# A decoder layer on one core: the residual loaded in two parts, the first expert blocks reordered, and work lists of their own for the mixer's first block, middle, last block and tail

## The chip, the cores and the metric

The kernel runs on one core of one Trainium2 chip. The metric is the device time of one execution in microseconds (us), as the median of several runs. Names of engines as the profile has them: PE is the matrix engine (TensorE), PEld its weight load, DVE the VectorE, ACT the ScalarE, POOL the GpSimd, SP the SyncE, which only issues DMAs here. PEq, ACTq, SPq and so on are the engines' instruction queues.

## The reference

One layer over 2048 tokens of width 1024, batch 1. Cut to what matters:

```python
h = rms_norm(x, g_pre_mix) * (1 + sc1) + sh1
cv, cg, q, f, i, g = split(h @ w_in)              # 1024 -> 3072
y = concat([conv_module(cv, cg, ...), hgrn2(q, f, i, g, ...)]) @ w_out
x = x + gt1 * rms_norm(y, g_post_mix)             # this x is the "residual" below
h = rms_norm(x, g_pre_ffn) * (1 + sc2) + sh2
y = hier_moe(h, ...)    # best of 4 groups, best 2 of its 8 experts, SwiGLU 1024 -> 256 -> 1024
x = x + gt2 * rms_norm(y, g_post_ffn)
```

The six vectors sh1 to gt2 are the product of silu(c) with w_ada (1024 x 6144). hgrn2 is a gated linear recurrence over chunks of 64 tokens, four heads of 128. In the experts every token is gathered twice into blocks of 128 rows that belong to one expert each; the inputs here give 48 blocks.

## The kernel before

There are two programs in a row. The mixer works through the tokens in four blocks t = 0..3 of 512 tokens. A block is a projection (24 half pieces of w_in, `piece_half`, `project`), beside which DVE runs the causal convolution, and then a list of short steps (`steps(t)`), which PE, ACT and DVE each read from a list `ORDER` written by hand: layer norm of the convolution (`mean`, `var`), the recurrence tile by tile (`A` scores, `B` state sums, `O` outputs, `oT` transposed outputs), the output projection two tiles late (`y`), the router (`r`, `l`), and the preparation of the next block (`T`, `xsum`, `xnorm`, `raw`, `high`, `input`, `piece`). One list serves all four blocks and a tail t = 4: `present` drops what a block does not have. Only the first block has parts of the adaLN product: `ada` (PE multiplies two halves of w_ada for scale2; DVE sums two halves for gate1), `columns`, `rows`, `bias`, `row`, `mods` and `gains`. The engines are tied by counting semaphores, so each list is followed strictly in order, and a step whose input is late holds up all behind it.

POOL loads the parts of w_ada into the buffer `wo` and, when their last sum is done (`ada_summed` 7), w_out into the same buffer; no `y` step can run before that. The part for the DVE sums (pieces 4 and 5) are loaded after the PE rows are through (`ada_used` 2 and 3).

The second program is routing, experts, combine. Routing ranks the assignments; its last part builds one-hot tables (`at_row`, `at_blk`) on ACT and DVE and multiplies them on PE (L1403), from which the row numbers of the blocks come. The experts go block by block: PE turns a gathered block (`turn`, L1690), multiplies it in four quarters with gate and up weights (`hidden`, L1700 to L1702, `pgu`), turns the hidden block (`turn_hidden`, L1719) and multiplies by w_down (`down`, L1712); ACT and DVE split each weight quarter into a high part and a rest (`w_high` L1748, `w_rest` L1825). SP holds three slots of weights. For each expert r it runs `serve`: it announces that the weights of r+1 have landed, loads gate and up of r+3 once the slot is free, then the down weights, and announces the down weights of r+1. The announcements stand in the same queue as the loads (L1586, `announce`). POOL gathers input rows, and adds each finished block to y in DRAM with a scatter (`store`, L1651) that first waits for the scatter before it. Combine reads y back, norms it and adds the residual x1. That residual, 8 MB, was stored to DRAM by the mixer, and SP loads it with eight DMAs of 1 MB (`load_residual`, L1515) behind `serve` of the third last expert.

Of the kernel before, what the change touches and what calls it, by code (L numbers as in the profile page):

```python
# [13 lines left out]
P = 128  # L14
# [65 lines left out]
def mixer_phase(nc, ap, c):  # L80

    with ExitStack() as ctx:
# [15 lines left out]
        hT_high = sb("hT_high", [P, KD, T], F32R)  # L98
        hT, hT_rest = overlaid("hT", [P, KD, T])
# [135 lines left out]
        FIRST_WORK = ("ada", "columns", "rows", "bias", "mods", "gains", "row")  # L235
# [32 lines left out]
        def _(sp):  # L268
# [33 lines left out]
            load_ada(sp, 10)  # L302
            sp.wait_ge(ada_summed, 8)
# [84 lines left out]
        def _(pe):  # L388
# [202 lines left out]
            def gain_rows():  # L591
# [5 lines left out]
                for n in (2, 3):  # L597
                    pe.wait_ge(*taken[n])
# [4 lines left out]
                last.then_inc(row_done, 1)  # L603

            def bias_rows():

                pe.wait_ge(bias_ready, 1)
                nc.tensor.matmul(bank[3][:, 0:NR], c.ones[0:1, :], c.brow[0:1, :], start=True, stop=True).then_inc(row_done, 1)
                for n in range(4):
                    taken[n] = mod_ready, 2  # L610

            ORDER = [("ada", 0), ("y", 0, 0), ("T", 0), ("mean",), ("T", 1), ("y", 0, 1), ("T", 2), ("var",), ("T", 3),
# [5 lines left out]

            def steps(t):
                for kind, *at in ORDER:  # L620
# [31 lines left out]
        def _(act):  # L652
# [184 lines left out]
            def save_turned(t, i):  # L837
# [6 lines left out]
            ORDER = [("ln", 0), ("xsum", 0), ("xsum", 1), ("ln", 1), ("ln", 2), ("raw", 0), ("end", 0), ("exps", 0), ("xsum", 2),  # L844
                     ("raw", 1), ("sq", 0), ("sq", 1), ("sq", 2), ("xsum", 3), ("sq", 3), ("raw", 2), ("exps", 1),
                     ("end", 1), ("raw", 3), ("ln", 3), ("exps", 2), ("end", 2), ("var",), ("ysum", 0), ("exps", 3),
                     ("end", 3), ("gate",), ("row",), ("key", 0), ("x1sum", 0), ("ysum", 1), ("key", 1), ("rin", 0), ("osq", 0),
# [3 lines left out]
                     ("osq", 3), ("orstd", 3), ("rin", 3), ("split", 1), ("turned", 2), ("turned", 3)]  # L851

            def steps(t):
                for kind, *at in ORDER:
# [31 lines left out]
        def _(dve):  # L886
# [223 lines left out]

            ORDER = [("group",), ("xnorm", 0), ("scan", 0), ("xnorm", 1), ("diff", 0), ("raw", 0), ("late", 0), ("centre",), ("xnorm", 2),
                     ("raw", 1), ("head", 0), ("scan", 1), ("diff", 1), ("xnorm", 3), ("raw", 2), ("scan", 2),
                     ("head", 1), ("diff", 2), ("raw", 3), ("scan", 3), ("head", 2), ("diff", 3), ("scale",),
                     ("head", 3), ("ynorm", 0), ("ada", 0), ("ada", 1), ("mask", 0), ("state", 0, 0), ("place", 0),
                     ("x1norm", 0), ("expert",), ("state", 0, 1), ("mods",), ("ynorm", 1), ("mask", 1), ("osave", 0),
                     ("state", 1, 0), ("oms", 0), ("gateo", 0), ("state", 1, 1), ("logit", 0), ("osave", 1),
                     ("x1norm", 1), ("last",), ("gains",), ("mask", 2), ("state", 2, 0), ("input", 0), ("place", 1),
                     ("oms", 1), ("input", 1), ("gateo", 1), ("input", 2), ("logit", 1), ("state", 2, 1), ("ynorm", 2),
                     ("osave", 2), ("rest", 0), ("x1norm", 2), ("mask", 3), ("oms", 2), ("input", 3), ("gateo", 2),
                     ("place", 2), ("state", 3, 0), ("ynorm", 3), ("osave", 3), ("logit", 2), ("x1norm", 3),  # L1120
                     ("oms", 3), ("state", 3, 1), ("gateo", 3), ("logit", 3), ("place", 3), ("rest", 1), ("late", 1)]

            def steps(t):
                for kind, *at in ORDER:
# [4 lines left out]
                    elif kind in FIRST_WORK:  # L1129
                        {"ada": lambda half: ada_sums(2, (half,)), "mods": modulation, "gains": gains}[kind](*at)  # L1130
# [27 lines left out]
            def gains():  # L1158
# [6 lines left out]
                for k in range(KD):  # L1165
                    mod_chain.step(V.tensor_scalar(c.wroute[:, k, :], c.wroute[:, k, :], c.scale2[:, k:k + 1], None, ALU.mult))
                dve.wait_ge(row_done, 4)
# [103 lines left out]

EARLY, LATE = slice(0, NTILES - 2), slice(NTILES - 2, NTILES)


def routing_stage(nc, ap, c):

    with ExitStack() as ctx:
# [4 lines left out]
        GROUP = 8  # L1282
# [60 lines left out]
    def route_scalar(act):  # L1343
# [21 lines left out]
        def rows_of(q):  # L1365
            part = slice(GROUP * q, GROUP * q + GROUP)
            for n in range(GROUP * q, GROUP * q + GROUP):
                last = A(at_row[:, n], lane[:], ACT.Abs, scale=-1.0, bias=parts[:, 0, n:n + 1])
            last.then_inc(route_act_step, 1)
            act.wait_ge(route_act_step, q)  # L1370
            A(at_row[:, part], at_row[:, part], ACT.Relu, scale=-1.0, bias=c.ones[:, 0:1]).then_inc(table_ready, 1)

        act.wait_ge(row_ready, 1)
        rows_of(2)
        place(0)
        place(1)
        place(2)
# [753 lines left out]
```

## Time and profile before

| | us |
|---|---|
| median of 3 runs | 1707.41 (1701.94 to 1713.5) |
| the profiled execution | 1703.3 |
| its span | 1701.5 |
| mixer, up to about | 1100 |
| routing, up to the first expert matmul | 1141 |
| expert blocks and the last scatter, up to about | 1656.5 |
| combine, up to the end | 1701.5 |

The span is from the first to the last instruction; 1.8 us lie around it. Times in the timeline are microseconds from the start of the span. Mean granted TensorE clock 0.953 of full speed.

### The profile page before, as it was taken

Reading aid. Unit: us, or ns where it says so; the run is one execution under the profiler, and the core shown is the slowest. Engines: PE = TensorE matmul, PEld = TensorE weight load, DVE = VectorE, ACT = ScalarE, POOL = GpSimd, SP = SyncE. Lnnn points to the kernel's source line nnn. Section 1 sums busy time; section 2 is a strip of 40 time slices with the busy share of each in tenths; the row PEclk is TensorE's granted clock in tenths of the full one; section 3 lists DMA queues with packets and bytes.
Section 4 is the critical chain, followed back from the end, with each engine's and each line's share of the span. In section 5 each row is a group of like instructions: output and inputs, shape, how many; then the busy total and the mean of one; then the engine's idle time right before and its main releaser. Section 6 shows DMA issues by size and latency. Waiting matters only on the chain. (4 is left out here: it accounts for less than half of the span.)

```text
span 1701.5 us, 23730 instructions
## 1 busy us (share of the span) xinstructions
PE 1541.9 (91%) x7341; PEld 1135.9 (67%) x7342; DVE 1234.0 (73%) x1949; ACT 875.1 (51%) x1534; POOL 374.0 (22%) x395
## 2 busy tenths in 40 slices
PE   2699978999999999999999999848999999999954
PEld 2588936688956788855889665436776777677731
DVE  4589766469895589885598964477788878887727
ACT  2322372333374423474324353346888778887726
POOL 1000000100001100001000011124676667666620
PEclk9999986999999999999999998859999999999986
DMA  9342343223333333332332343268999988889879
GB/s 329 122 149 89 110 167 130 75 75 99 100 102 97 99 100 97 114 100 75 87 99 75 124 125 112 75 232 271 348 303 276 337 247 242 228 235 328 248 243 385
DMA packets 200419, 291.24 MB, mean 171 GB/s; under 512 B 10558, under 2 KB 158171, under 8 KB 200346
## 3 DMA queue, kind: packets, MB, share of 16 engines
q1 hardware_dynamic: 170720, 197.15, 34.0%
q0 software_dynamic: 29360, 92.99, 19.9%
q8 instruction: 44, 0.72, 0.2%
q14 instruction: 29, 0.24, 0.0%
q10 hardware_dynamic: 266, 0.14, 0.0%
HBM read 240.42 MB, written 59.26 MB: 176 GB/s over the span
## 5 line engine op out<-in xcount | busy, mean ns | idle before, releaser
L952 DVE SCALAR_TENSOR_TENSOR cv<-late_rows,taps,cv 128x512 f32<-128x512 f32 x480 | 321.8, 746 | 0.1
L1825 DVE TENSOR_TENSOR w_rest<-wgu,w_high 128x1024 fp32r<-128x1024 f32 x192 | 234.4, 1223 | 96.1 <-ACT w_high L1748 94.1
L1748 ACT ACTIVATE w_high<-wgu 128x1024 fp32r x192 | 201.9, 1054 | 104.5 <-PE pgu L1702 92.5
L495 PE MATMUL bank<-wo,yT 128*128 128x512 f32 x512 | 227.9, 602 | 2.5 <-ACT hT L671 2.5
L466 PE MATMUL bank<-hT_high,tiles_operand 128*128 128x512 f32 x512 | 201.2, 393 | 9.8 <-DVE hT_operand L925 8.5
L467 PE MATMUL bank<-hT_operand,tiles_operand 128*128 128x512 f32 x512 | 200.5, 392 | 0.0
L468 PE MATMUL bank<-hT_high,win_operand 128*128 128x512 f32 x512 | 200.3, 391 | 0.0
L495 PEld LDWEIGHTS bank<-wo,yT 128*128 128x128 f32 x512 | 97.2, 193 | 118.8 <-issue 118.8
L1712 PE MATMUL py<-wd,hTe 128*128 x384 | 172.6, 592 | 0.9 <-ACT yb L1775 0.9
L1700 PE MATMUL pgu<-w_high,x_high 128*128 128x512 f32 x384 | 157.8, 411 | 0.0
L1701 PE MATMUL pgu<-w_rest,x_high 128*128 128x512 f32 x384 | 153.0, 398 | 0.0
L1702 PE MATMUL pgu<-w_high,x_rest 128*128 128x512 f32 x384 | 151.4, 394 | 0.0
L475 PE MATMUL bank<-tiles_operand,hT_high 128*128 128x256 f32 x512 | 145.8, 285 | 0.0
L476 PE MATMUL bank<-win_operand,hT_high 128*128 128x256 f32 x512 | 145.5, 284 | 0.0
L477 PE MATMUL bank<-tiles_operand,hT_operand 128*128 128x256 f32 x512 | 145.4, 284 | 0.0
L930 DVE TENSOR_TENSOR win_operand<-win,tiles_operand 128x2048 fp32r<-128x2048 f32 x48 | 109.8, 2288 | 42.9 <-ACT tiles_operand L693 42.9
L1712 PEld LDWEIGHTS py<-wd,hTe 128*128 128x128 f32 x384 | 72.5, 189 | 73.8 <-issue 70.2
L1651 POOL DMA_INDIRECT y_dram<-yb,places x48 | 93.3, 1945 | 112.6 <-DMA y_dram<-yb,places 66.4
L466 PEld LDWEIGHTS bank<-hT_high,tiles_operand 128*128 128x128 f32 x512 | 96.8, 189 | 30.9 <-issue 10.3
L468 PEld LDWEIGHTS bank<-hT_high,win_operand 128*128 128x128 f32 x512 | 96.8, 189 | 20.3
L467 PEld LDWEIGHTS bank<-hT_operand,tiles_operand 128*128 128x128 f32 x512 | 96.9, 189 | 20.0
L309 POOL DMA_DIRECT2D tiles<-x_in x16 | 8.7, 549 | 414.1 <-PE bank L477 404.4
(366 smaller groups left out, 2841.6 us busy)
## 6 DMA issues: line engine op xcount, KB each, us to landing
win<-w_in_in SPq DMA_DIRECT2D x64, 512.0 KB, 5.1
wgu<-w_gate_in SPq DMA_DIRECT2D x32, 1024.0 KB, 7.1
wgu<-w_up_in SPq DMA_DIRECT2D x32, 1024.0 KB, 12.1
wd<-w_down_in SPq DMA_DIRECT2D x32, 1024.0 KB, 11.4
win<-w_in_in SPq DMA_DIRECT2D x16, 1024.0 KB, 5.0
wo<-w_ada_in POOLq DMA_DIRECT2D x6, 2048.0 KB, 9.5
y_dram<-zeros POOLq DMA_DIRECT2D x17, 512.0 KB, 5.8
tiles<-x_in POOLq DMA_DIRECT2D x16, 512.0 KB, 6.2
```

The source lines that it names most:

```text
L466: nc.tensor.matmul(out[:], high[:, k, cols], hT_high[:, k, :], start=(k == 0), stop=False)
L467: nc.tensor.matmul(out[:], high[:, k, cols], hT_rest[:, k, :], start=False, stop=False)
L468: last = nc.tensor.matmul(out[:], rest[:, k, cols], hT_high[:, k, :], start=False, stop=(k == KD - 1))
L475: nc.tensor.matmul(to, hT_high[:, k, tok], high[:, k, :], start=(k == 0), stop=False)
L495: last = nc.tensor.matmul(out[:], yT[:, w % 2, k, :], wo[:, k, half * 512:(half + 1) * 512], start=(k == 0), stop=(k == KD - 1))
L952: ins = V.scalar_tensor_tensor(out=cv[:, j], in0=u[:, j, w:w + T], scalar=tap, in1=cv[:, j], op0=ALU.mult, op1=ALU.add)
L1700: nc.tensor.matmul(pgu[s][:], x_high[:, k, :], w_high[:, k, :], start=(k == 0), stop=False)
L1701: nc.tensor.matmul(pgu[s][:], x_high[:, k, :], w_rest[:, k, :], start=False, stop=False)
L1702: last = nc.tensor.matmul(pgu[s][:], x_rest[:, k, :], w_high[:, k, :], start=False, stop=(k == KD - 1))
L1712: last = nc.tensor.matmul(py[half][:], hT[:, k, :], c.wd[:, bass.ds(slot, 1), k, half * 512:(half + 1) * 512].rearrange("p a n -> p (a n)" ...
L1748: A(w_high[:, QK * q:QK * q + QK, :], c.wgu[:, bass.ds(slot, 1), QK * q:QK * q + QK, :].rearrange("p a k n -> p (a k) n"), ACT.Copy).then_ ...
L1825: V.tensor_tensor(w_rest[:, part, :], c.wgu[:, bass.ds(slot, 1), part, :].rearrange("p a k n -> p (a k) n"), w_high[:, part, :].bitcast(F3 ...
```

## The change

Three things are changed.

First, mixer lists. Each engine's `ORDER` becomes four: `FIRST` (t = 0), `MIDDLE`, `FINAL` (t = 3) and `TAIL`. MIDDLE and FINAL hold the same steps in the same order as before, with those left out that were dropped anyway. TAIL differs on DVE alone: the two `logit` steps stand behind `x1norm 1` and `last`. FIRST is a new order. On it the `bias` copy on DVE becomes a step of its own (`bcopy`), so that bank 3 has its own release count.

Second, the residual. Four of the eight loads (rows of tiles 0 to 7) go into a new tile `x1_early`, which lies over the two operand buffers of the mixer's projection (`hT_high`, `hT_operand`); SP issues them after the last projection, between two late w_ada loads. The other four follow `serve(0)` (one), `serve(1)` (one) and `serve(2)` (two).

Third, routing and first expert blocks. In the tables ACT and DVE alternate row and block tables, and PE takes them in five groups; ACT loads the table set of Silu at the end of routing. PE puts the second `turn` in the middle of the first block's quarters, and `turn_hidden(0)` behind `hidden(1)`; one round is taken out of its loop. On ACT and DVE some steps of block 1 change places.

```diff
-            ORDER = [("ada", 0), ("y", 0, 0), ("T", 0), ("mean",), ("T", 1), ("y", 0, 1), ("T", 2), ("var",), ("T", 3),
...
+            FIRST = [("mean",), ("ada", 0), ("ada", 1), ("T", 0), ("var",), ("A", 0), ("T", 1), ("B", 0), ("O", 0), ("T", 2),
...
             def steps(t):
-                for kind, *at in ORDER:
+                for kind, *at in FIRST if t == 0 else TAIL if t == NB else FINAL if t == NB - 1 else MIDDLE:
...
             sp.wait_ge(proj_ready, NB * AU)
             load_ada(sp, 10)
+            for s in x1_stored:
+                sp.wait_ge(s, 16 * EARLY_ROWS // 2)
+            load_residual(sp, ap, c, range(EARLY_ROWS // 2))
             sp.wait_ge(ada_summed, 8)
...
-        for i, (q, tables, rows) in enumerate(((2, 4, 1), (0, 4, 2), (1, 4, 3), (3, 6, 3))):
+        for first, past, tables, rows in ((0, 8, 1, 2), (8, 16, 2, 3), (NEAR, 24, 4, 3), (16, NEAR, 4, 4), (24, NA, 5, 4)):
...
         sp.wait_ge(c.routed, 4)
+        late_pairs = {0: (4,), 1: (5,), 2: (6, 7)}
         for s in range(WSLOTS):
             serve(s, s, 1)
+            load_residual(sp, ap, c, late_pairs[s])
         with sp.Fori(1, ROUNDS) as g:
             for s in range(WSLOTS):
                 serve(g * WSLOTS + s, s, g + 1)
         for r in range(ROUNDS * WSLOTS, NE):
             serve(r, r % WSLOTS, r // WSLOTS + 1)
-            if r == NE - WSLOTS:
-                load_residual(sp, ap, c, range(NTILES // 2))
...
         turn(0, 0, 1)
+        pe.wait_ge(c.routed, 4)
+        hidden(0, 0, (0, 1))
         turn(1, 1, 1)
-        pe.wait_ge(c.routed, 4)
-        hidden(0, 0)
+        hidden(0, 0, (2, 3))
         pe.sem_inc(y_ready, 1)
+        turn(2, 0, 2)
+        hidden(1, 1)
         turn_hidden(0)
+        down(0)
+        turn_hidden(1)
+        turn(3, 1, 2)
+        hidden(2, 0)
+        down(1)
+        turn_hidden(2)
         n_rounds = load_rounds(pe)
-        with pe.Fori(0, n_rounds) as q:
+        with pe.Fori(1, n_rounds) as q:
```

PE in the first block of the mixer, from the end of the projection, before: `wo,cols` are the w_ada rows, `pS<-cv` and `pO<-late_rows` the mean and variance, `ident,win` a turned tile of the next block, `ones,tiles` the columns.

```order
L412 MATMUL bank<-wo,cols 1x512 x8
L405 MATMUL bank<-ident,win 128x128 x8
L519 MATMUL pS<-cv,ones 128x512 x4
L405 MATMUL bank<-ident,win 128x128 x16
L526 MATMUL pO<-late_rows,ones 128x512 x4
L405 MATMUL bank<-ident,win 128x128 x8
L412 MATMUL bank<-wo,cols 1x512 x8
L540 MATMUL pS<-heads_buf 128x128 x4
```

The same place now:

```order
L521 MATMUL pS<-cv,ones 128x512 x4
L414 MATMUL bank<-wo,cols 1x512 x16
L407 MATMUL bank<-ident,win 128x128 x8
L528 MATMUL pO<-late_rows,ones 128x512 x4
L542 MATMUL pS<-heads_buf 128x128 x4
L547 MATMUL pT<-ident,heads_buf 128x128 x4
L407 MATMUL bank<-ident,win 128x128 x8
```

Both w_ada rows now stand directly behind the mean, and three of the four turned tiles behind the first scores.

SP behind the first load into a freed weight slot, now (before, the row with `x_all` was not there, and eight such loads stood near the end of the queue):

```order
L1592 DMA wgu<-w_gate_in 128x8x256
L1593 DMA wgu<-w_up_in 128x8x256
L1577 DMA x_all<-x_dram 128x2x1024
L1643 TENSOR_LOAD rank_expert
L1643 ISA x2
```

A residual load now stands between the weights of one expert and the announcement for the next.

## Rows read from the trace of the kernel before

**Rows 1.** The page: granted clock and DMA share (tenths), 40 slices of 42.5 us.

```profile
PEclk9999986999999999999999998859999999999986
DMA  9342343223333333332332343268999988889879
```

**Rows 2.** Stretches: us, busy us of PE, PEld, DVE, ACT, POOL, clock, DMA share, GB/s.

```profile
216.20:326.70 110.50, 92.92 (x377) 55.05 (x376) 69.04 (x139) 50.20 (x104) 5.93 (x8) 0.83 0.36 129
1200.00:1611.00 411.00, 410.83 (x1719) 289.05 (x1718) 328.87 (x493) 330.98 (x533) 269.06 (x243) 1.00 0.91 278
```

**Rows 3.** Timeline, PE, first block: start, us, what, idle before and releaser.

```profile
233.69 1.94 PE L405 MATMUL bank<-ident,win 128*128 128x128 f32 x8 [4.96 <-ACT hT L671]
241.21 7.03 PE L412 MATMUL bank<-wo,cols 128*1 128x512 f32 x16
253.57 2.08 PE L540 MATMUL pS<-heads_buf 128*128 128x128 f32 x8 [5.33 <-DVE heads_buf L1026]
263.75 3.57 PE L418 MATMUL bank<-ones,grow 1*128 1x1 f32 x16 [3.48 <-DVEq L910]
293.10 8.67 PE L495 MATMUL bank<-wo,yT 128*128 128x512 f32 x16
304.54 14.00 PE L495 MATMUL bank<-wo,yT 128*128 128x512 f32 x32
```

**Rows 4.** Timeline, POOL and DVE, first block: w_ada and w_out loads, DVE sums.

```profile
248.53 0.74 POOL L201 DMA_DIRECT2D wo<-w_ada_in  x1 [23.87 <-PE bank L412]
263.99 0.88 POOL L380 DMA_DIRECT2D wo<-w_out_in  x1 [14.71 <-DVEq L910]
...
258.39 5.25 DVE L906 SCALAR_TENSOR_TENSOR tiles<-wo,cols,tiles 128x1024 f32<-128x1024 f32 x4 [0.25 <-DVE tiles L906]
```

**Rows 5.** Timeline, routing and first expert blocks: ACT, then PE.

```profile
1121.41 2.43 ACT L1368 ACTIVATE at_row<-lane,parts 128x128 bf16<-128x128 bf16 x8
1149.74 1.28 ACT L1768 ACT_TABLE_LOAD   x1
1181.36 2.00 ACT L1748 ACTIVATE w_high<-wgu 128x1024 fp32r x2 [5.61 <-PE pgu L1702]
...
1140.41 1.12 PE L1690 MATMUL pt<-ident,xg 128*128 128x128 f32 x4 [3.08 <-DVE x_raw L1834]
1151.94 0.44 PE L1719 MATMUL ph<-ident,hh 128*128 128x128 f32 x2 [2.71 <-DVE hh L1844]
1186.65 0.44 PE L1719 MATMUL ph<-ident,hh 128*128 128x128 f32 x2 [1.93 <-DVE hh L1844]
```

**Rows 6.** SP: its waits from 1160 to 1183, then its issues (timeline).

```profile
SPq L1586 <- DMA wd<-w_down_in: 5.5, 1, 5.5
...
1169.20 6.11 SPq L1536 DMA_DIRECT2D wd<-w_down_in  x2
...
1224.50 6.07 SPq L1531 DMA_DIRECT2D wgu<-w_up_in  x1
1611.03 8.01 SPq L1515 DMA_DIRECT2D x_all<-x_dram  x7
1619.08 4.09 SPq L1515 DMA_DIRECT2D late_rows<-x_dram  x1
```

**Rows 7.** Timeline, the last blocks: ACT, then PE.

```profile
1623.48 2.00 ACT L1748 ACTIVATE w_high<-wgu 128x1024 fp32r x2 [11.97 <-SPq L1586]
...
1616.73 3.59 PE L1712 MATMUL py<-wd,hTe 128*128 x8
1628.76 0.69 PE L1719 MATMUL ph<-ident,hh 128*128 128x128 f32 x2 [8.44 <-DVE hh L1844]
1637.24 3.59 PE L1712 MATMUL py<-wd,hTe 128*128 x8
```

**Rows 8.** Timeline of POOL: two of the last three scatters.

```profile
1632.34 1.65 POOL L1651 DMA_INDIRECT y_dram<-yb,places  x1 [10.93 <-ACT yb L1775]
1642.53 1.59 POOL L1651 DMA_INDIRECT y_dram<-yb,places  x1 [6.22 <-DMA y_dram<-yb,places]
```

More of the change, by code:

```diff
@@ L234, in mixer_phase @@
         NEXT_WORK = ("T", "piece", "xsum", "raw", "high", "split", "xnorm", "input", "rest")
-        FIRST_WORK = ("ada", "columns", "rows", "bias", "mods", "gains", "row")
+        FIRST_WORK = ("ada", "columns", "rows", "bias", "mods", "gains", "row", "bcopy")
         LAST_WORK = ("late", "last", "group", "expert")
@@ L1108, in gate_outputs @@
                 last.then_inc(o_gated, 1)
[L1111 to L1121, printed above, removed]
@@ L1123, in steps @@
+            TAIL = [("group",), ("ynorm", 0), ("x1norm", 0), ("expert",), ("ynorm", 1), ("x1norm", 1), ("last",), ("logit", 0), ("logit", 1)]
             def steps(t):
-                for kind, *at in ORDER:
+                for kind, *at in FIRST if t == 0 else TAIL if t == NB else FINAL if t == NB - 1 else MIDDLE:
                     if not present(kind, at, t):
@@ L1363, in place, with distances @@
             A(at_blk[:, part, 0], at_blk[:, part, 0], ACT.Copy, scale=here[:]).then_inc(table_ready, 1)
[L1365 to L1371, printed above, removed]
+        def distances(first, last):
+            for n in range(first, last):
+                ins = A(at_row[:, n], lane[:], ACT.Abs, scale=-1.0, bias=parts[:, 0, n:n + 1])
+            ins.then_inc(route_act_step, 1)
         act.wait_ge(row_ready, 1)
-        rows_of(2)
+        distances(NEAR, NEAR + 8)
         place(0)
+        distances(NEAR + 8, NA)
         place(1)
+        act.wait_ge(route_act_step, 3)
+        A(at_row[:, NEAR:NA], at_row[:, NEAR:NA], ACT.Relu, scale=-1.0, bias=c.ones[:, 0:1]).then_inc(table_ready, 1)
         place(2)
-        rows_of(3)
         place(3)
+        act.preload_act_table_set("silu_and_others")
         act.wait_ge(weight_psum, 1)
@@ L1450, in route_vector @@
             V.tensor_tensor(at_blk[:, part, 1], at_blk[:, part, 0], bc(turn_of[:, part], TAB), ALU.mult).then_inc(equal_ready, 1)
[L1451 to L1454 removed]
+            if q < 2:
+                row_table(GROUP * q, GROUP * q + GROUP)
+        row_table(16, NEAR)
         L(V.tensor_scalar(counted[:], padded[:], 1.0 / P, None, ALU.mult))
@@ L1513, in load_residual @@
     for n in parts:
-        rows = c.x1_all[:, 2 * n:2 * n + 2] if n < NTILES // 2 - 1 else c.late_rows[:, 0:2 * D].rearrange("p (t n) -> p t n", t=2)
+        if 2 * n < EARLY_ROWS:
+            rows = c.x1_early[:, 2 * n:2 * n + 2]
+        elif n < NTILES // 2 - 1:
+            rows = c.x1_all[:, 2 * n - EARLY_ROWS:2 * n - EARLY_ROWS + 2]
+        else:
+            rows = c.late_rows[:, 0:2 * D].rearrange("p (t n) -> p t n", t=2)
         eng.dma_start(rows, ap["x1"][2 * n * P:(2 * n + 2) * P, :]
@@ L1691, in turn, with hidden @@
                 last.then_inc(x_turned, 1)
-        def hidden(b, s):
-            for q in range(NQ):
+        def hidden(b, s, quarters=range(NQ)):
+            for q in quarters:
                 pe.wait_ge(w_rest_ready, 4 * b + q + 2)
```

110 lines of the change are left out of this document (85 added, 25 removed), and 15 rows, old and new, of tables (FINAL, FIRST, MIDDLE, ORDER).

## The prediction

> **What bounds the kernel now.** I read the page's slices first: PE is the engine to follow, and the reader is to see where its clock drops, since the clock falls after PE has stood idle. Counted from one, it does so in slices 6 and 7 (8 and 6 tenths of full speed), in slices 25 to 27 and in the last two [rows 1]. The table of stretches says the same in numbers. From 1200 to 1611 us PE is busy 410.8 of 411 us at full clock, so nothing there can be gained but by less PE work, and the change removes none [rows 2]. From 216.2 to 326.7, the short steps of the mixer's first block, it is busy 92.9 of 110.5 us at a mean clock of 0.83. With two levels (1.2 and 2.4 GHz) that is 110.5 x 0.17 x 2 = 37.6 us at the lower one, of which 17.6 can be the idle time: about 20 us of work went at half speed.
>
> Then the timeline of PE, where each wait stands with its releaser. In the first block PE waits 4.96 us for a turned tile, 5.33 for the scores' inputs and 3.48 for the sums of gate1 (released by DVE, L910) before it can do the columns; the first output projection starts at 293.10 [rows 3]. The last of these comes from a chain over four engines: PE ends its second w_ada row (7.03 us from 241.21), POOL issues the load of the last gate1 piece at 248.53, DVE waits for it and ends at 263.64, POOL then issues w_out at 263.99 [rows 3, 4].
>
> In the experts there are three stalls. At the start PE waits 3.08 and 2.71 us, the second one behind an ACT table load of 1.28. At block 4 ACT idles 5.61 us before the weights of that block (1181.36) and PE 1.93 at 1186.65 [rows 5]; the waits of the SP queue show why: it stood 5.5 us for down weights (L1586) issued at 1169.20, and the announcement that block 4's gate and up weights have landed stands behind that [rows 6]. Near the end SP spends 12.1 us, 1611.03 to 1623.17, on issuing the eight residual loads [rows 6], ACT waits 11.97 us for the announcement behind them, PE 8.44 us [rows 7]. After that only three scatters and the combine are left, and the scatters follow PE [rows 8].
>
> **The change part by part.**
>
> Mixer, first block. I replayed the new order by hand with the durations of the rows. The mean (eight rows of 128x512, half as long as a w_ada row's sixteen, 3.6 us) and both w_ada rows (2 x 7.03) now run back to back from 216.3 and end at 234.0 instead of 248.2. So POOL issues the last gate1 piece 14 us earlier. DVE's two sums (5.25 us for four steps [rows 4], so some 10 for both) now stand around the last decayed head, so A 0 starts near 245 instead of 253.57, and the sums end near 250 instead of 263.6; w_out is issued then and lands long before it is read. The columns (twice 3.57 at half clock [rows 3]) end near 264, against 270.9. From there to the first `y` I count B 1, T 3, O 1, A 2, oT 0, B 2, rows, O 2, oT 1: some 18 us of PE work of the lengths that the same steps have in the timeline, and 3 for waits on DVE, whose list now has the masks and states between them: 285. Then bias and A 3 (1.7) and four `y` halves, two of which took 14.00 at full clock, and 8.67 against 7.0 for one that began at the lower [rows 3]: 28 + 1.7 + 1.7 puts B 3 at 316.4. Before, this stood at 326.7, the end of the stretch. Gain 10 to 10.5; I take 10.5. Ends: all idle time and half speed gone, -27.6 (17.6 and half of the 20); or nothing gained and one new wait like the largest there, +5.3.
>
> MIDDLE and FINAL keep their order, DVE's `logit` in the tail is moved behind two steps and PE has work besides: 0. The four early residual loads (4.2 MB) lie on DMA engines that are busy 2 to 4 tenths in slices 24 to 26 [rows 1]. At the mean 278 GB/s of the expert stretch they take 15 us [rows 2], and what is queued behind them on SP, the last w_ada piece, is read at the end of a list that took 110 us in the first block: 0. If this cover were gone it would cost 15.
>
> Routing. ACT builds 12 row tables instead of 16, at 2.43 / 8 = 0.30 us each [rows 5]: 1.2 less. DVE gets four more and ends later, and index_ready is then set by both. Between -1.2 and +1.2, I take -0.3.
>
> First expert blocks. The first quarters no longer stand behind the second `turn` (most of the 3.08), the second turned hidden block no longer behind a wait of 2.71, and the table load of 1.28 goes to an idle stretch of ACT. As some of this is one chain I take 4.0 for the start of block 2; ends 1.3 and 7.
>
> ScalarE: Activation LUTs, section "What ACT_TABLE_LOAD costs", a page of the Trainium skill, has a switch at about 1283 ns plus 1380 ns of drain. The row shows 1.28 with the next ACTIVATE directly behind it and no drain before it; by the page the term would be 1.4 us larger.
>
> The late residual loads give it back. Pairs 6 and 7 are issued in front of the announcement for block 4: seven loads took 8.01 us at the end, 1.14 each, so 2.3 [rows 6]. The down weights of expert 3, for which SP already stands, have pairs 4 and 5 ahead of them; 1 MB takes 3.8 us at 278 GB/s [rows 2] and about half of one is not yet through: 1.7. Together +4.0, and the gain of 4.0 is lost at block 4. Ends 0 (an idle queue) and 4 x 6.07 = 24.3, the longest issue in the trace [rows 6]; I am near the lower end, as the queue held one load then, not four.
>
> End of the experts. `down` goes from 1616.73 to 1637.24 [rows 7], 20.5 us for one block. PE did 1719 matmuls in 411 us [rows 2], at 42 a block that is 10.04 us. With no loads in front of the announcement 20.5 - 10.0 = 10.5 us go: the 8.44 of waiting and 2 of half clock. What is late next are the scatters: 10.2 us from one to the next under the residual's traffic [rows 8]. They now have no such traffic, so they follow. Ends: 0 if they don't follow, 12 if SP's whole time goes.
>
> Sum: -10.5 - 0.3 - 4.0 + 4.0 - 10.5 = -21.3. The profiled execution took 1703.3 us (span 1701.5 and 1.8 around it): 1682.0. The median of the runs shown, 1707.41, lies 4.1 above the profiled one; on that scale it is 1686.
>
> **The rivals.**
>
> 1. The first block gains little. For: DVE's first gate1 sum now stands ahead of the last head, and it waits for a w_ada piece that was never on the path; a slow landing holds A 0 and all behind it. Against: the piece is issued 9 us before. If A 0 starts where it did, only the columns and `y` chain gains, some 2 us: 1686 + 8.5 = 1694.5.
>
> 2. DMA becomes the bound of the expert stage. For: its share is 0.91 over 411 us and 8 to 9 tenths in slices 29 to 37 [rows 1, 2], and 4.2 MB are moved there from the end. Against: PE lost 0.2 us in that stretch. Price: the full 15.1 us in place of the 4.0: 1697.
>
> DMA: Bandwidth & Descriptors, section "Queues, rings and completion order", a page of the Trainium skill, says that each DMA engine goes round the queues packet by packet. By that POOL's gathers and scatters slow down beside SP's residual loads too, though another queue issues them. This is the rule that speaks against the change, and it is how this rival would work.
>
> 3. Slower: SP's queue. Should each of the four late loads hold SP as long as the longest issue, 6.07 us [rows 6], the announcements in blocks 2 to 4 come 24.3 us late, PE stands cold (+2), and the sum is -21.3 - 4.0 + 26.3 = +1.0: 1708.4. It decides from 5.8 us an issue on. Against: the mean of the seven loads was 1.14, with the queue filling up behind them.
>
> 4. More gain: the first block gives 16 and the start of the experts keeps its 4: 1686 - 5.5 - 4 = 1676.5.
>
> **How the numbers follow.** Forecast 0.56, rivals 0.16, 0.11, 0.04 and 0.13. A measurement of this kernel can tell about 1% from no change. 1% is 17 us, so faster means below 1690.3. The forecast with its own spread of 6 us gives 0.44 of its 0.56, rival 4 0.13, rival 1 0.05, rival 2 0.02: 0.64. Slower by 1% needs rival 3 and more: 0.03. The rest, 0.33, is within 1%. The range goes from 1674 (rival 4) to 1699 (rivals 1 and 2 inside, 3 outside).
>
> **What would show it.** Right: in the first block the w_ada rows ending near 234, w_out issued near 250, the first `y` near 285, B 3 near 316; the expert loop's stall at block 4 still there; no wait of ACT for L1586's successor near the end; the step from `down` to `down` 10.0 us up to the last block. Wrong: PE idle inside 1200 to 1600 (rival 2), long issue times of the four loads with x_all or late_rows (rival 3), A 0 not earlier than 250 (rival 1), scatters that end less than 8 us earlier against PE's last block.

## The result, and the profile after

The changed kernel takes 1693.57 us (median of 9 runs, 1691.11 to 1700.88), the kernel before 1705.16 in the runs beside it. The ratio is 0.9949, with a 95% interval of 0.9926 to 0.9972: 8.7 us less, where 21.3 were forecast. The time lies in the range that was stated, but 12.6 us of the gain did not come. The profiled execution took 1693.1 us (span 1691.3, 10.2 under the span before).

The first block, in the stretch up to its last B step and in PE's timeline:

```profile
216.20:314.90 98.70, 88.18 (x381) 50.98 (x379) 66.38 (x133) 49.49 (x102) 5.93 (x8) 0.91 0.40 144
```

```profile
233.50 0.59 PE L414 MATMUL bank<-wo,cols 128*1 128x512 f32 x1
244.90 1.74 PE L542 MATMUL pS<-heads_buf 128*128 128x128 f32 x8 [3.87 <-DVE heads_buf L1053]
260.37 1.95 PE L441 MATMUL bank<-ones,tiles 128*128 128x1 f32 x16
284.04 1.02 PE L497 MATMUL bank<-wo,yT 128*128 128x512 f32 x2
307.80 7.13 PE L497 MATMUL bank<-wo,yT 128*128 128x512 f32 x16 [1.13 <-DVEq L1222]
314.87 0.82 PE L559 MATMUL pD<-heads_buf,scr 64*128 64x128 f32 x5
```

POOL issues w_out at 250.36:

```profile
250.36 0.89 POOL L382 DMA_DIRECT2D wo<-w_out_in  x1 [15.22 <-DVEq L937]
```

These answer to [rows 2 to 4]. Every mark lies within 2 us of the forecast one, and B 3 starts at 314.87 where it started at 326.67: 11.8 us are won, and the mean clock rose from 0.83 to 0.91.

They are not there when the mixer ends. The output projections of all blocks, as one line of the trace, with the starts of the first and the last of them; first before, then after:

```profile
L495 PE MATMUL bank<-wo,yT x512: 590/592/1220, 293.1 to 1085.9; 128*128 128x512 f32 x171
```

```profile
L497 PE MATMUL bank<-wo,yT x512: 590/592/697, 284.0 to 1083.4; 128*128 128x512 f32 x171
```

The last one starts 2.5 us earlier, so 9.3 of the 11.8 are lost in blocks 1 to 3. PE did not wait more there: the page's groups of the projection show longer matmuls (first before, then after; mean in ns behind the busy time):

```profile
L467 PE MATMUL bank<-hT_operand,tiles_operand 128*128 128x512 f32 x512 | 200.5, 392 | 0.0
```

```profile
L469 PE MATMUL bank<-hT_operand,tiles_operand 128*128 128x512 f32 x512 | 203.6, 398 | 0.0
```

As the ends of matmuls overlap, the better measure is the step from start to start. Between 100 and 110 us, in block 0 and far from anything that the change orders anew, PE does nothing but such matmuls. The first and the last in that window, of 46 before and of 44 after (`hT_high` and `hT_operand` together are the hT of the text, `win_operand` and `tiles_operand` the pieces of w_in; all are of type fp32r):

```profile
99.77 0.39 PE L466 MATMUL bank<-hT_high,tiles_operand 128*128 128x512 f32 x1
...
109.97 0.39 PE L466 MATMUL bank<-hT_high,tiles_operand 128*128 128x512 f32 x1
```

```profile
99.69 0.39 PE L469 MATMUL bank<-hT_operand,tiles_operand 128*128 128x512 f32 x1
...
109.77 0.40 PE L470 MATMUL bank<-hT_high,win_operand 128*128 128x512 f32 x1
```

That is 10.20 / 45 = 226.7 ns before and 10.08 / 43 = 234.4 after. There are 3 x 512 of them, 384 in each block. 7.7 ns on each of the 1152 in blocks 1 to 3 makes 8.9 of the 9.3 us. In block 0 the slower step cost little: the last of its 384 matmuls starts at 155.1 before and at 155.5 after.

In the experts, ACT's and PE's waits around block 4, the late residual loads on SP, and the stretches that show what PE lost:

```profile
1178.54 2.00 ACT L1819 ACTIVATE w_high<-wgu 128x1024 fp32r x2 [7.69 <-SPq L1648]
1200.43 2.01 ACT L1819 ACTIVATE w_high<-wgu 128x1024 fp32r x2 [3.67 <-SPq L1648]
1212.45 2.00 ACT L1819 ACTIVATE w_high<-wgu 128x1024 fp32r x2 [4.11 <-SPq L1648]
...
1183.82 0.59 PE L1781 MATMUL ph<-ident,hh 128*128 128x128 f32 x2 [4.01 <-DVE hh L1915]
1192.06 3.59 PE L1774 MATMUL py<-wd,hTe 128*128 x8
1217.73 0.44 PE L1781 MATMUL ph<-ident,hh 128*128 128x128 f32 x2 [1.74 <-DVE hh L1915]
```

```profile
1142.32 1.02 SPq L1577 DMA_DIRECT2D x_all<-x_dram  x1
1151.37 2.31 SPq L1577 DMA_DIRECT2D x_all<-x_dram  x1
1176.85 0.37 SPq L1577 DMA_DIRECT2D x_all<-x_dram  x1
1177.26 0.47 SPq L1577 DMA_DIRECT2D late_rows<-x_dram  x1
1182.69 5.69 SPq L1598 DMA_DIRECT2D wd<-w_down_in  x1
```

```profile
1200.00:1611.00 411.00, 407.27 (x1697) 285.30 (x1697) 325.77 (x489) 329.11 (x530) 260.54 (x241) 1.00 0.91 276
```

The stall at block 4 is still there and longer: 7.69 us on ACT for 5.61, 4.01 on PE for 1.93 [rows 5]. PE's busy time between 1200 and 1611, 410.8 us before [rows 2], has holes of 3.7 us. The announcements behind the first late one (L1648) came late as well: ACT waits 3.67 and 4.11 us for two of them, and PE 1.74 us behind the second. The four issues cost SP 4.2 us, not the 24 of rival 3.

The end is as forecast. ACT doesn't wait there, and the step from `down` to `down` is 9.15 us (1618.39 to 1627.54) where it was 20.5 [rows 7]:

```profile
1618.39 3.59 PE L1774 MATMUL py<-wd,hTe 128*128 x8
1627.54 3.59 PE L1774 MATMUL py<-wd,hTe 128*128 x8
1632.26 3.69 PE L1774 MATMUL py<-wd,hTe 128*128 x8 [0.90 <-ACT yb L1846]
```

```profile
1632.84 1.59 POOL L1713 DMA_INDIRECT y_dram<-yb,places  x1 [2.96 <-DMA y_dram<-yb,places]
1640.10 1.57 POOL L1713 DMA_INDIRECT y_dram<-yb,places  x1 [5.46 <-DMA y_dram<-yb,places]
```

The last scatters stand 7.3 us apart and no longer 10.2 [rows 8].

The budget of the two profiled executions. The marks are the start of B 3, of the last output projection, of the first `turn`, of the last but two `down`, and the end:

| stretch | before | after | difference | forecast |
|---|---|---|---|---|
| up to B 3 | 326.67 | 314.87 | -11.8 | -10.5 |
| to the last output projection | 759.2 | 768.5 | +9.3 | 0 |
| to the first turn (1133.44; 1130.02) | 47.5 | 46.6 | -0.9 | -0.3 |
| to down at 1616.73; 1618.39 | 483.3 | 488.4 | +5.1 | 0 (-4.0 + 4.0) |
| to the end | 84.8 | 72.9 | -11.9 | -10.5 |
| sum | 1701.5 | 1691.3 | -10.2 | -21.3 |

Two rows failed: the second and the fourth. The second compares with a lucky execution: of the ten profiled kernels here whose projection has the fast step, the kernel before has the shortest stretch from B 3 to the last output projection, 759.2 us; the other nine lie between 762.3 and 769.3. The longer step, 8.9 us of the 9.3, does not hang on that.

### The profile page after: what moved, and what is told of

Same layout as the page of the kernel before. It is cut to its first block and busy times, and to the rows that moved or that the text cites. A ratio compares the mean times of both kernels' runs of the same rounds, so it can differ in the third digit from the quotient of the medians.

```text
span 1691.3 us, 23716 instructions
## 1 busy us (share of the span) xinstructions
PE 1543.5 (91%) x7340; PEld 1130.4 (67%) x7342; DVE 1233.8 (73%) x1950; ACT 873.8 (52%) x1529; POOL 367.2 (22%) x395
## 5 line engine op out<-in xcount | busy, mean ns | idle before, releaser
L497 PE MATMUL bank<-wo,yT 128*128 128x512 f32 x512 | 224.2, 594 | 3.6 <-ACT hT L683 2.5
L957 DVE TENSOR_TENSOR win_operand<-win,tiles_operand 128x2048 fp32r<-128x2048 f32 x48 | 109.8, 2287 | 52.8 <-ACT tiles_operand L705 52.6
L468 PEld LDWEIGHTS bank<-hT_high,tiles_operand 128*128 128x128 f32 x512 | 97.0, 189 | 33.6 <-issue 10.3
L1713 POOL DMA_INDIRECT y_dram<-yb,places x48 | 90.1, 1877 | 113.9 <-DMA y_dram<-yb,places 59.8
```

Source lines behind the costliest of these rows:

```text
L468: nc.tensor.matmul(out[:], high[:, k, cols], hT_high[:, k, :], start=(k == 0), stop=False)
L497: last = nc.tensor.matmul(out[:], yT[:, w % 2, k, :], wo[:, k, half * 512:(half + 1) * 512], start=(k == 0), stop=(k == KD - 1))
```

## Experiment 1: where hT lies

The lists of blocks 1 and 2 are those of before but for steps that were absent there anyway, yet their matmuls are slower, in block 0 too. What else changed is the place of hT in SBUF. So that x1_early can lie over it, the diff allocates hT_high and hT_operand ahead of the mixer's small tensors. These take 2048 + 256 + 1152 + 160 + 512 + 64 + 3 x 4096 = 16480 bytes per partition (sizes rounded up to 32), and hT moves down by so much: hT_high from 46208 to 29728, hT_operand from 62592 to 46112. The w_in pieces, the other operand of the projection, stay at 78976 and 103552.

I first thought of alignment to 64 bytes. One kernel shifts hT by 32 bytes in the kernel before, one puts hT exactly where the changed kernel has it, one shifts it back by 32 in the changed kernel.

In before_shift32:

```diff
+        sb("pad0", [P, 8])
         hT_high = sb("hT_high", [P, KD, T], F32R)
         hT, hT_rest = overlaid("hT", [P, KD, T])
+        sb("pad1", [P, 8])
```

In before_hT_first:

```diff
...
+            c.hT_high = mb("hT_high", [P, KD, T], F32R)
+            with nc.sbuf_tensor("hT", [P, KD, T], F32) as c.hT:
+                pass
+            c.hT_rest = mb("hT_operand", [P, KD, T], F32R)
             c.restart = mb("restart", [P, T])
```

In after_shift32:

```diff
+        sb("pad0", [P, 8])
         with ExitStack() as projected:
...
             c.scoreT = mb("scoreT", [P, 2, DC])
+            mb("pad1", [P, 8])
...
+            eb("pad2", [P, 8])
```

> The kernel before with hT_high and hT_operand 32 bytes further in SBUF (an unused tile of 32 bytes ahead of them and one behind, so that all other operands of TensorE keep their place modulo 64). In the changed kernel every 512-column matmul of the projection starts 232 to 234 ns after the one before, against 227.5 in the kernel before, in all four blocks; 1536 of them make about 9 us, the size of what the gain of the first block loses by the end of the mixer. Theory P (placement): what counts is that hT lies at a multiple of 64 bytes before and 32 beyond one after. Then this kernel has steps of 232 ns and takes 7 to 9 us more than the kernel before. Rival D (distance: which part of SBUF hT lies in) and rival L (the work that other engines do by the new lists): steps of 227.5 ns, same time as before within 3 us.

> The kernel before with hT_high and hT_operand at exactly the addresses that they have in the changed kernel (29728 and 46112), everything else as before, no list changed. Theory P and rival D: steps of 232 ns in the projection, 7 to 9 us more than the kernel before. Rival L: 227.5 ns and no difference.

> The changed kernel with three unused tiles of 32 bytes, so that hT_high and hT_operand lie at a multiple of 64 bytes again and all others keep their place modulo 64. Theory P: steps of 227.5 ns, 7 to 9 us less than the changed kernel, about 1685 on its scale. Rivals D and L: 232 ns, no difference from the changed kernel.

Measured: steps of 233.4, 234.3 and 232.3 ns. before_hT_first has no new list, and its step is that of the changed kernel (45 rows, 10.31 / 44):

```profile
99.62 0.40 PE L465 MATMUL bank<-hT_high,tiles_operand 128*128 128x512 f32 x1
...
109.93 0.39 PE L467 MATMUL bank<-hT_high,win_operand 128*128 128x512 f32 x1
```

It takes 0.51% more than before (0.30 to 0.72), 8.7 us. So the place alone makes the slower step, and rival L falls. But after_shift32, which theory P wanted at the step of before (227.5 in the expectation; the rows give 226.7), stayed slow: alignment to 64 isn't it.

The next theory was alignment of both operands to 128 bytes. In after_aligned128 three tensors of 224 bytes stand ahead of hT, in before_win64 64 unused bytes stand behind it; before_mixer_lists takes the new mixer lists alone.

In after_aligned128:

```diff
+        c.brow, c.lb, c.oneless = sb("brow", [P, NR]), sb("lb", [P, NCH]), sb("oneless", [P, NCH])
         with ExitStack() as projected:
...
```

In before_win64:

```diff
         hT, hT_rest = overlaid("hT", [P, KD, T])
+        sb("pad", [P, 16])
```

In before_mixer_lists:

```diff
-            ORDER = [("ada", 0), ("y", 0, 0), ("T", 0), ("mean",), ("T", 1), ("y", 0, 1), ("T", 2), ("var",), ("T", 3),
+            FIRST = [("mean",), ("ada", 0), ("ada", 1), ("T", 0), ("var",), ("A", 0), ("T", 1), ("B", 0), ("O", 0), ("T", 2),
...
```

> The changed kernel with hT_high and hT_operand at multiples of 128 bytes (three small tensors, brow, lb and oneless, are kept in front of them, 224 bytes), with all other operands of TensorE where they were modulo 128. The runs so far give the step of a 512-column projection matmul as 226.6 ns where hT and the w_in pieces both lie at 0 modulo 128, and 233 to 234.4 ns at (hT, w_in) = (32, 0), (32, 64) and (64, 64). Theory P128 (both must be at 0 modulo 128): 226.6 ns and 256-column steps of 120.0 ns; 1536 x 7.7 = 11.8 us less than the changed kernel, about 1680 in the profile. Rival D (the part of SBUF that hT lies in): 234 ns and no gain.

> The kernel before with an unused tile of 64 bytes behind hT, so that hT stays at 0 modulo 128 and the w_in pieces (win, tiles) lie at 64. Theory P128: 512-column steps of 232 to 234 ns, 9 to 12 us more. Rival H (only the place of hT, which is the stationary operand there, counts): 226.6 ns. For the 256-column matmuls, where the roles are changed: 120.0 ns if their speed goes by hT, 116.7 if by the w_in pieces (they ran at 116.7 at (32, 64)).

> The kernel before with the new mixer work lists and bias_to_rows alone: hT stays where it was, residual, routing and experts as before. Theory P: steps of 226.6 ns, so the 11.8 us that the first block gains are still there when routing starts: 1689.5 in the profile, 11 to 12 us less than before. Rival L (the lists lose it again in blocks 1 to 3): under 4 us less.

Measured: 233.5, 233.3 and 226.7 ns. P128 falls as well, since after_aligned128 had both at a multiple of 128. So does H: in before_win64 hT didn't move. The new lists keep the fast step.

What all slow kernels share is the difference between the two addresses. Before, hT_high and the first pieces are 32768 apart, and every such pair is a multiple of 8192 apart; in the slow kernels the difference is off by 32 to 128 bytes. Theory Q went by that.

In before_all32:

```diff
+        sb("pad", [P, 8])
         hT_high = sb("hT_high", [P, KD, T], F32R)
```

In after_same_offset:

```diff
+        c.lb, c.oneless = sb("lb", [P, NCH]), sb("oneless", [P, NCH])
+        sb("pad", [P, 8])
         with ExitStack() as projected:
...
-            c.brow = mb("brow", [P, NR])
-            c.taps = mb("taps", [P, NCH * CW])
-            c.lb, c.oneless = mb("lb", [P, NCH]), mb("oneless", [P, NCH])
+            small = mb("brow", [P, NR + NCH * CW])
+            c.brow, c.taps = small[:, 0:NR], small[:, NR:NR + NCH * CW]
```

In before_hT_256:

```diff
-            c.zeros = mb("zeros", [P, 64])
...
+            c.hT_rest = mb("hT_operand", [P, KD, T], F32R)
+            c.zeros = mb("zeros", [P, 64])
```

In before_hT_2048:

```diff
-            c.restart = mb("restart", [P, T])
...
+            c.hT_rest = mb("hT_operand", [P, KD, T], F32R)
+            c.restart = mb("restart", [P, T])
```

> The kernel before with an unused tile of 32 bytes ahead of hT_high, so that hT and all mixer tensors behind it (win, tiles, wo, yT) move by 32 bytes together. In the kernel before, hT_high, hT_operand and the w_in pieces all lie at 5248 modulo 8192; in every kernel with slow projection steps (232 to 234.4 ns) they differ, by 32, 64, 96 or 128 bytes. Theory Q (what counts is that the two operands of a matmul lie at the same address modulo some power of two over 128): 226.6 ns, no difference from before over 3 us. Rival A (some absolute place of the operands): 233 ns and 8 to 12 us more.

> The changed kernel with hT_high at 29824 and hT_operand at 46208, both equal to the w_in pieces modulo 8192 (brow and taps share a tensor, lb and oneless and 32 unused bytes stand ahead of hT); x1_early still overlays hT. Theory Q: 512-column steps of 226.6 ns, 11.8 us less than the changed kernel by the projection, a span near 1680. Rival A: 233 to 234 ns, no gain.

> The kernel before with zeros (256 bytes) allocated behind hT instead of in front, so that hT_high and hT_operand lie 256 bytes lower and differ from the w_in pieces by 256 modulo 8192. If equality modulo 256 is enough: steps of 226.6 ns and no difference from before. If a larger power is needed: 232 to 234.4 ns, 8 to 12 us more.

> The kernel before with restart (2048 bytes, one row of 512 columns of hT or of a piece) allocated behind hT, a difference of 2048 modulo 8192. If equality modulo 2048 or less is enough: 226.6 ns and no difference from before. If 4096 or 8192 is needed: 232 to 234.4 ns, 8 to 12 us more.

All four have the fast step. The window of before_hT_256 (45 rows, 9.97 / 44 = 226.6 ns):

```profile
99.81 0.39 PE L465 MATMUL bank<-hT_high,tiles_operand 128*128 128x512 f32 x1
...
109.78 0.39 PE L467 MATMUL bank<-hT_high,win_operand 128*128 128x512 f32 x1
```

| kernel | distance of hT and pieces from a multiple of 256 | step, ns | ratio to before (95%) |
|---|---|---|---|
| before | 0 | 226.7 | 1 |
| before_all32 | 0 | 226.7 | 0.9995 (0.9966 to 1.0024) |
| before_hT_256 | 0 | 226.6 | 1.0008 (0.9985 to 1.0032) |
| before_hT_2048 | 0 | 226.7 | 1.0003 (0.9981 to 1.0025) |
| before_mixer_lists | 0 | 226.7 | 0.9934 (0.9914 to 0.9954) |
| after_same_offset | 0 | 226.6 | 0.9930 (0.9903 to 0.9956) |
| before_shift32 | 32 | 233.4 | 1.0018 (0.9992 to 1.0044) |
| before_win64 | 64 | 233.3 | 1.0040 (1.0013 to 1.0067) |
| before_hT_first | 96 | 234.3 | 1.0051 (1.0030 to 1.0072) |
| changed kernel | 96 | 234.4 | 0.9949 (0.9926 to 0.9972) |
| after_shift32 | 128 | 232.3 | 0.9947 (0.9917 to 0.9976) |
| after_aligned128 | 128 | 233.5 | 0.9953 (0.9928 to 0.9978) |

The six other profiled kernels fit: 226.7 in the four with distance 0, 234.2 and 232.3 in after_late_18_21 (96) and after_aligned_late_18_21 (128). The step is 226.6 or 226.7 ns where stationary and moving operand lie at the same address modulo 256, and 232 to 234 at each other distance tried (32, 64, 96, 128), wherever both lie (before_all32). So rivals A and D fall too: hT lies only 96 bytes further in after_same_offset than in the changed kernel, and the step is the fast one. Why this is so, no run shows. The Trainium skill, SBUF — State Buffer, section "SBUF: two separate sides", has it that PE's ports never wait for anyone. Stationary and moving operand are both PE's own, and no run tells whether reading the one delays the other; a writer who takes from that page that an operand's place costs nothing is 8.7 us out by before_hT_first.

Mending the place in the changed kernel did not bring 11.8 us: after_same_offset has a span of 1691.0. Its first `turn` starts at 1125.49, 4.5 us before that of the changed kernel, and from there to the `down` of block 45 it needs 492.5 us for 488.4. What is missing stands mostly in the granted clock. Over the whole span it was 0.956 in after_same_offset and 0.965 in the changed kernel; 0.009 of 1691 us is 15.2 us. That is not chance of one execution alone: the mean over the timed runs is 0.951 (10 runs) against 0.958 (9 runs), each to 0.002, which is 11.5 us; the ratios differ by only 0.19% (3.2 us), with intervals that overlap. With the old lists the slow step had a higher mean clock in before_hT_first and before_shift32 (0.950 and 0.951, where before had 0.947 beside them), not in before_win64 (0.948 and 0.948). So what the place costs in all is best read from timed runs, 8.7 us (5.1 to 12.3) in before_hT_first, where 1536 steps of 7.6 ns are 11.7. Whether the shorter step itself brings the lower clock, no run shows.

The clock also differs between executions of one program. Here are two stretches of blocks 2 and 3 in before and in before_experts_order, which has the mixer of before unchanged (clock behind PE's busy time):

```profile
750.00:770.00 20.00, 16.92 (x147) 1.00 0.41 132
980.00:1000.00 20.00, 17.19 (x122) 1.00 0.42 109
```

```profile
750.00:770.00 20.00, 17.65 (x141) 0.91 0.40 130
980.00:1000.00 20.00, 17.19 (x100) 0.91 0.35 96
```

0.91 over 20 us is 3.6 us at the lower of the two levels (1.2 and 2.4 GHz), so a single profile doesn't carry a difference of 2 to 4 us in this place. No run shows that the new lists make such drops more frequent: from B 3 to the last output projection the kernels with the fast step take 765.0 to 767.9 us with the new lists (four) and 759.2 to 769.3 with the old (six). By timed runs the lists alone bring 0.66% (11.2 us), all that the first block wins.

## Experiment 2: the late residual loads

In after_late_18_21 pairs 4 to 7 are issued behind serves 18 to 21, where the DMA share was 0.79 (1402 to 1473 us, before and after alike); before_experts_order has the new routing and the new order of the first expert blocks but no early or late loads.

In after_late_18_21:

```diff
-        late_pairs = {0: (4,), 1: (5,), 2: (6, 7)}
+        late_pairs = {18: (4,), 19: (5,), 20: (6,), 21: (7,)}
+        ROUNDS = 6
         for s in range(WSLOTS):
             serve(s, s, 1)
-            load_residual(sp, ap, c, late_pairs[s])
...
             serve(r, r % WSLOTS, r // WSLOTS + 1)
+            load_residual(sp, ap, c, late_pairs.get(r, ()))
```

In before_experts_order:

```diff
...
+        pe.wait_ge(c.routed, 4)
+        hidden(0, 0, (0, 1))
         turn(1, 1, 1)
...
```

> The changed kernel with the four late residual loads moved from behind serves 0 to 2 to behind serves 18 to 21 of SP (about 1402 to 1473 us, DMA share 0.75 to 0.83); the loop over experts is one piece shorter and those serves are unrolled. Theory R (the four loads are what costs the time at block 4 and in 1195 to 1280): ACT's wait before block 4 stays under 4 us, down(3) comes 4 us earlier, PE loses under 0.5 us in 1200 to 1280, in all 6 to 8 us less than the changed kernel. Rival W (the weights of the first experts cannot come sooner in any case, whatever else is loaded): down(3) at most 1 us earlier, in all 0 to 2 us less.

> The kernel before with the routing tables and the new order of the first expert blocks alone (residual still at the end, mixer and layout as before). Theory R (the late residual loads cost the time at block 4): the start of block 1's down comes 10 to 12 us after block 0's, down(3) 3 to 5 us earlier than before, counted from the first projection column of routing, and this stays until the end: 4 to 5 us less than before. Rival W (weights cannot come sooner): down(3) within 1 us of before, 0 to 1 us less.

Measured for after_late_18_21: span 1684.2, 7.1 under the changed kernel, as theory R has it; the ratio to before is 0.9926 (0.9897 to 0.9955), by which it is 3.9 us under the changed kernel, with intervals that overlap. The `down` of blocks 2 and 7, and a stretch, there and in the changed kernel:

```profile
1175.25 3.59 PE L1775 MATMUL py<-wd,hTe 128*128 x8
...
1228.08 3.59 PE L1775 MATMUL py<-wd,hTe 128*128 x8
```

```profile
1200.00:1280.00 80.00, 79.83 (x336) 1.00 1.02 326
```

```profile
1176.22 3.60 PE L1774 MATMUL py<-wd,hTe 128*128 x8
...
1235.39 3.59 PE L1774 MATMUL py<-wd,hTe 128*128 x8
```

```profile
1200.00:1280.00 80.00, 77.69 (x323) 1.00 1.01 321
```

Before, PE lost nothing there:

```profile
1200.00:1280.00 80.00, 80.00 (x337) 1.00 1.01 326
```

As the mixers differ, I count from the first `turn`, and in the last column from the `down` of block 2 to that of block 7. The first group has the four late loads behind serves 0 to 2, the second behind serves 18 to 21, the third at the end as before (residual_alone comes below, the last three of the second group in Experiment 3):

| kernel | first turn | to down of block 3 | to down of block 45 | down 2 to down 7 |
|---|---|---|---|---|
| changed kernel | 1130.02 | 62.0 | 488.4 | 59.2 |
| after_same_offset | 1125.49 | 65.1 | 492.5 | 61.2 |
| after_shift32 | 1132.91 | 61.7 | 490.3 | 60.9 |
| after_aligned128 | 1132.72 | 61.4 | 487.9 | 59.8 |
| residual_alone | 1139.37 | 62.3 | 490.3 | 60.1 |
| after_late_18_21 | 1129.12 | 58.5 | 482.3 | 52.8 |
| after_aligned_late_18_21 | 1137.81 | 62.0 | 484.7 | 54.0 |
| after_same_offset_late | 1123.57 | 61.1 | 485.3 | 55.3 |
| both_mends_again | 1126.12 | 62.6 | 488.4 | 56.2 |
| before_experts_order | 1136.09 | 58.8 | 481.7 | 53.3 |
| before | 1133.44 | 61.4 | 483.3 | 53.9 |

The seven other kernels of the third group, all with the old order of the expert blocks, lie at 59.1 to 61.6, 482.2 to 484.1 and 53.0 to 54.4. The last column parts the groups: 59.2 to 61.2 us with the loads behind serves 0 to 2, 52.8 to 56.2 in the thirteen kernels that have them elsewhere. By the means of the two sets (60.25 and 53.97) the late loads cost 6.3 us, 2.6 of them from the `down` of block 2 to that of block 3 and 3.7 in the next four blocks. The column up to block 3 does not part the groups: the pair of profiles above gives 3.5 us there, but three kernels with the loads moved need 61.1 to 62.6, as long as the changed kernel. The timed runs agree with the last column. Moving the loads lowers the ratio from 0.9949 to 0.9926, from 0.9953 to 0.9917 (after_aligned128) and from 0.9930 to 0.9897 and 0.9877 (after_same_offset), that is by 3.9 to 9.0 us, each time the same way, though each pair's intervals overlap or touch.

So rival W, with at most 2 us in all, falls, though not by its mark at block 3. Theory R has the cause right. For the new order of the first expert blocks it wanted 3 to 5 us, and that is not what came: 58.8 up to block 3 against 59.1 to 61.6 in the eight kernels with the old order, and 481.7 up to block 45 against 482.2 to 484.1, about 1.5 us by the mean in both places and from one profile; timed alone it is 0.9994 (0.9965 to 1.0022), nothing that can be told.

The third kernel has the residual in two parts alone, with hT at equal addresses modulo 256 (as in after_same_offset):

In residual_alone:

```diff
+            load_residual(sp, ap, c, range(EARLY_ROWS // 2))
...
+            load_residual(sp, ap, c, late_pairs[s])
...
-                load_residual(sp, ap, c, range(NTILES // 2))
```

> The kernel before with the residual in two parts alone (loads as in the changed kernel), hT_high and hT_operand equal to the w_in pieces modulo 8192, old mixer order, old routing, old order of the first expert blocks. If the parts add: 11 us less at the end of the experts and 5 to 6 more by the late loads, so 5 to 6 us less than before, step 226.6 ns. If the late loads only hurt because the new expert order asks for its weights earlier (rival W): 9 to 11 us less.

```profile
1200.00:1280.00 80.00, 75.86 (x311) 1.00 1.02 320
```

Its end gives back what it should (9.1 us from the `down` at 1629.67 to the next, where before needs 20.5), but it takes 0.9992 (0.9969 to 1.0015) of before, not the 5 to 6 us less of the additive case: 7.0 us of the 11.4 are lost up to block 45, 4.1 of them in the stretch shown, where PE lost nothing before. By itself this part of the change is worth little. The old expert order does not protect it (60.1 us in the last column of the table), so rival W falls here too.

## Experiment 3: both mends

The changed kernel with the late loads moved, first with the hT of after_aligned128, then with that of after_same_offset, and the latter once more with more rounds (edits as above).

> Both mends in the changed kernel: hT at a multiple of 128 bytes, the four late residual loads behind serves 18 to 21. If the two losses add: 11.8 + 7.1 = 18.9 us less than the changed kernel, a profiled span of 1672 to 1673 against 1691.3. If the end of the experts is held by scatters or by weights, at least 5 us of it is missing.

> The same with the four late residual loads behind serves 18 to 21. If both mends add: 11.8 + 7.1 us less than the changed kernel, a span of 1672 to 1674 where the start of the kernel runs at full clock. Rival A: as after_late_18_21, 1684.

> The kernel of after_same_offset_late once more with more rounds: the changed kernel with hT equal to the w_in pieces modulo 8192 and the four late residual loads behind serves 18 to 21. Its four timed runs gave a ratio of 0.9897. If the mends are real it stays between 0.988 and 0.992, at 6 to 10 us under the changed kernel; if those four were lucky, 0.993 to 0.995.

after_aligned_late_18_21, with its slow step (232.3 ns), had a span of 1696.1 and a ratio of 0.9917 (0.9886 to 0.9948). In its profiled execution the clock was at 6 tenths in the second slice, where before and after have 9, so its span says little. after_same_offset_late had a span of 1682.0 and 0.9897 (0.9851 to 0.9942), its repetition 1688.0 and 0.9877 (0.9851 to 0.9903), with a median of 1685.62 us. That is 21 us less than before and the fastest kernel here, a little faster than the 0.988 to 0.992 expected; its interval lies wholly under the changed kernel's. The expected span of 1672 to 1674 was not reached. The granted clock was 0.961 and 0.959 in the two spans, against 0.965 in the changed kernel: 0.004 and 0.006 of 1690 us are 7 and 10 us. From the first `turn` to the `down` of block 45 they took 485.3 and 488.4 us where after_late_18_21 took 482.3. What made these losses, no run shows.

## Why the prediction was wrong

- First block, -10.5: right, -11.8 in the profile and 11.2 by before_mixer_lists. The replay held at every mark. Rival 1 (A 0 held by the gate1 sum) did not come: 244.90 against 245.
- "MIDDLE and FINAL keep their order ...: 0": this step failed. I costed the moved allocation of hT at nothing, indeed didn't cost it at all, and looked at the order alone. Moving hT made each 512-column matmul of the projection 7.7 ns longer: +8.9 in blocks 1 to 3 by its own steps, and 8.7 of all by before_hT_first. This is the largest miss of the sum.
- Early residual loads, 0: nothing speaks against it. They are issued from 952.74 us on, in slice 23 and behind block 3's projection. From B 3 to the last output projection after_same_offset, which has them, and before_mixer_lists, which has not, both take 765.1 us, and the stretch from there to the first turn did not get longer (-0.9 in the changed kernel).
- Routing, -0.3: -0.9 for that whole stretch.
- First expert blocks, -4.0: mis-sized, about -1.5 at block 3 and at block 45 by the one profile that has them without late loads; by its timed runs -1.0 us (-6.0 to +3.8).
- Late residual loads, +4.0: mis-sized, +6.3. I priced their place in the queue up to block 4 and let the debt end there. Up to the `down` of block 3 they cost 2.6 us, and 3.7 more in the four blocks behind it, which I had at nothing: at a DMA share of 1.01 from 1200 to 1280 the weights didn't catch up, and further announcements came late too (ACT's 3.67 and 4.11, PE's 1.74). There is a slip in the term as well: half of 3.8 is 1.9, not 1.7. The 7 us of residual_alone lie between my 4.0 and the 15.1 of rival 2, nearer to the former: its mechanism was there, its price not. Whether POOL's gathers slowed down beside the loads by the rule of the Trainium skill that I cited with rival 2 (DMA: Bandwidth & Descriptors, section "Queues, rings and completion order"), no run here shows.
- End of experts, -10.5: right, -11.4 for the step (20.5 to 9.15). The stretch behind the `down` of block 45 takes 72.4 to 73.6 us in all nine kernels with the split residual and 83.3 to 85.1 in all nine without.

Rivals 3 and 4 did not come. With +8.7 for the place, -1.5 for -4.0 and +6.3 for +4.0, the forecast's sum would have been -7.8; measured were -8.7 by the ratio and -10.2 by the profile. The three numbers are measured afterwards, each to some us, so that the sum comes out is no proof of them. That the time lay in the range all the same owes something to chance: the range allowed for a failure of the first block or of the experts, and none of its bounds had the term that failed most.

## What to carry to other kernels

When a diff moves a tensor, work out the new address of each matmul operand and its distance to the one it is multiplied with: here a difference of 32 to 128 modulo 256 bytes cost 2.5 to 3.4% of each 512-column matmul, with no wait in the profile, only a step that is longer everywhere. Compare start-to-start steps of the same matmuls in a stretch that the change doesn't touch. A transfer taken from a stall at the end was paid again in part where the DMA share was 1.01; behind serves 18 to 21, where it had been 0.79, it cost less. And a single profile is one draw: the 3.5 us at block 3 in one pair of profiles were not there in three others.

## What the runs showed of the hardware that was not expected

- The step of 128x512 matmuls on fp32r operands goes by the two operands' addresses relative to each other modulo 256: 226.6 or 226.7 ns in ten kernels with equal addresses, 232.3 to 234.4 in eight with distances of 32 to 128.
- 256-column matmuls, where the pieces are stationary and hT moves, go another way: 119.9 to 120.0 ns from start to start at distances 0 and 96, but 116.7 in before_shift32 (32), 117.8 in before_win64 (64) and 118.6 in after_shift32 (128), in the first 96 of them in block 0 (from about 156 us). That fits the small cost of before_shift32: 1536 x 6.7 ns are 10.3 us (0.60%), beyond its interval (-0.08 to 0.44%), and less 1536 x 3.3 ns they are 5.2 us (0.31%), inside.
- The period of an expert block is 10.03 us in most kernels, but 10.00 in the five that moved the expert tensors by 64 or 96 bytes (after_shift32, after_same_offset, after_same_offset_late, both_mends_again, residual_alone).
- The clock of the same mixer in the same stretch was 1.00 in one execution and 0.91 in another, and the mean over timed runs was 0.951 in after_same_offset against 0.958 in the changed kernel, which differ in the place of hT.
